# A forgetting-attention stage on one core: the row of least scores turned on TensorE instead of through DRAM, and the value products of a pair in another order

## The chip, the core and the metric

The kernel runs on one core of a Trainium2 chip. The metric is the device time of one execution in microseconds (us). TensorE (PE in the rows) multiplies; its weight loads are a row of their own (PEld). VectorE is DVE, ScalarE is ACT, GpSimd is POOL, and SyncE (SP) issues most of the DMAs. TensorE works at one of two clocks, 1.2 or 2.4 GHz; the profile prints the granted clock of a stretch as a share of the higher one.

## The reference, cut to what matters

The whole program is one decoder layer over 2048 tokens of width 1024: a combined input projection, three token mixers (attention, pooling, spatial gating), a gated merge with an output projection, and a mixture of 32 experts. The change touches only the attention, which has 8 heads of width 64:

```python
for blk in range(S // Q_BLOCK):
    ...
    s = jnp.einsum('bhqd,bhkd->bhqk', qb, kb).astype(jnp.float32) * scale
    s = s + c[:, :, q0:q1, None] - c[:, :, None, :q1]
    mask = (q0 + jnp.arange(Q_BLOCK))[:, None] >= jnp.arange(q1)[None, :]
    s = jnp.where(mask, s, -jnp.inf)
    p = jax.nn.softmax(s, axis=-1)
    outs.append(jnp.einsum('bhqk,bhkd->bhqd', p.astype(vb.dtype), vb))
```

The softmax needs each query's extreme score before the exponent is taken. The kernel works with negated scores, so it looks for the least one.

## The kernel before, in words

The function `attend` is one stage between the projection and the merge. A head's 2048 queries are 4 chunks of 512 (`CH`, `NCH` = 4), and the keys are 16 tiles of 128. Every product is split into rounded high and low parts to keep fp32 precision. The stage does three things per head, all of them interleaved in one loop over steps `t`:

- **Sweep.** For each tile of 128 queries (stationary) against up to 512 keys (moving), TensorE writes a piece of scores into one of two banks `a_ps`, and VectorE reduces it to a minimum per query (`reduce_piece`, L1199). A head has 40 pieces, two per step. When the last piece of a chunk is reduced, `set_least` (L1206) writes the chunk's 512 minima into `least_r`, one query per partition.
- **Score.** `score(t)` needs the same minima as a row: partition 96 (`ROW_M`) of `q_a`, multiplied by a row of -1 in `k_a`, so that the first product (L1113) already subtracts them. Keys are now on the partitions, and a step treats a pair of key tiles against a chunk of queries: four products (L1113 and L1114, twice), and two masks (L1117) on the diagonal.
- **Weigh.** ScalarE takes the exponent (`probs`, L1159) and its rounded copy `p_hi` (L1163), GpSimd the remainder `p_lo` (L1003), and `weigh(t)` accumulates six products with the values: for each of the two key tiles high by high (L1134), low by high (L1135), high by low (L1136).

The minima reach their row through DRAM: SyncE stores `least_r` (L1053, 4 bytes per query), waits until the store has landed, and loads the row into `q_a` (L1059). `score` waits for that load at a chunk's first step. After a chunk's last step ScalarE copies its output and row sums to `o_sb` (L1170), SyncE stores the sums (L1062) and loads them back onto 64 partitions (L1067), VectorE inverts them in four quarters (L1213) and scales (L1219), and SyncE stores the result (L1070).

A head has 20 steps (`PER_HEAD`), a chunk `c` has `2(c + 1)` of them, and the stage has 160. Sweeps run `LEAD` = 12 steps ahead of the scores. The order of work on each engine is written out by the loops: TensorE does, in step `t`, `score(t + 1)`, the sweep pieces `2(t + LEAD)` and `2(t + LEAD) + 1`, and `weigh(t - 1)`. A sweep piece needs its bank back, so it waits for the reduction of the piece two before. `sweep_end(n)` is the step in which the last piece of chunk `n` is reduced: for the fourth chunk of a head that is 5 steps before its first scores' step, for the first one 11. SyncE runs the same count of steps, with its waits in that order, and everything behind a wait on it is late with it.

## Time and profile before

| | us |
|---|---|
| median of 3 runs | 2892.64 (2892.48 to 2894.08) |
| the profiled execution's own time | 2893.51 |
| its span, first to last instruction | 2891.8 |
| projection and branches, up to the attention | about 1198 |
| attention | 1198 to 1803 |
| of that: scores, values and sweeps, first score product to last value product | 1237.9 to 1791.4 |
| merge and experts | from 1803 |

The times are positions in the profiled execution, counted from the start of its span. What lies outside the attention is not touched by the change, apart from line numbers. The stage starts when the engines leave the projection, and the merge starts when the last chunk's result is stored, so what the attention loses or gains goes into the total one to one.

### The profile page before, as it was taken

Reading aid. Unit: us, or ns where it says so; the run is one execution under the profiler, and the core shown is the slowest. Engines: PE = TensorE matmul, PEld = TensorE weight load, DVE = VectorE, ACT = ScalarE, POOL = GpSimd, SP = SyncE. Lnnn points to the kernel's source line nnn. Section 1 sums busy time; section 2 is a strip of 40 time slices with the busy share of each in tenths; the row PEclk is TensorE's granted clock in tenths of the full one; section 3 lists DMA queues with packets and bytes.
Section 4 is the critical chain, followed back from the end, with each engine's and each line's share of the span. In section 5 each row is a group of like instructions: output and inputs, shape, how many; then the busy total and the mean of one; then the engine's idle time right before and its main releaser. Section 6 shows DMA issues by size and latency. Waiting matters only on the chain. (4 is left out here: it accounts for less than half of the span.)

```text
span 2891.8 us, 37151 instructions
## 1 busy us (share of the span) xinstructions
PE 2596.8 (90%) x11850; PEld 2075.8 (72%) x11850; DVE 1455.3 (50%) x1795; ACT 1033.8 (36%) x1370; POOL 983.9 (34%) x562
## 2 busy tenths in 40 slices
PE   7999998999999999678888886899889948999995
PEld 5877776888888888555666664688778836777774
DVE  6367754432000000345555664677443368888984
ACT  6222221211111111045555554200021107888884
POOL 2211111111112112046666665344232223444443
PEclk9999999999999999779999998899989968999998
DMA  6233321112222222323344341877554329888884
GB/s 186 76 101 106 102 77 51 37 51 66 73 69 76 69 72 69 87 58 74 76 76 76 78 76 33 262 195 211 149 182 166 138 99 374 294 283 281 295 278 99
DMA packets 257136, 377.40 MB, mean 131 GB/s; under 512 B 40416, under 2 KB 157152, under 8 KB 248864
## 3 DMA queue, kind: packets, MB, share of 16 engines
q1 hardware_dynamic: 243520, 334.41, 37.4%
q0 software_dynamic: 13536, 41.96, 5.7%
q8 instruction: 45, 0.74, 0.1%
q14 instruction: 35, 0.29, 0.0%
HBM read 315.21 MB, written 112.46 MB: 148 GB/s over the span
## 5 line engine op out<-in xcount | busy, mean ns | idle before, releaser
L358 PE MATMUL p_main<-hT_hi,p_w_hi 128*128 128x512 f32 x1504 | 607.4, 404 | 0.0
L358 PE MATMUL p_main<-hT_hi,p_w_lo 128*128 128x512 f32 x1504 | 586.9, 390 | 0.0
L358 PE MATMUL p_main<-hT_lo,p_w_hi 128*128 128x512 f32 x1504 | 586.4, 390 | 0.0
L1003 POOL TENSOR_TENSOR at_p_lo<-at_probs,at_p_hi 128x1024 fp32r<-128x1024 f32 (+1 forms) x160 | 351.0, 2209 | 238.9 <-ACT at_p_hi L1163 237.1
L98 POOL TENSOR_TENSOR p_w_hi<-p_w_raw,ones_col 128x1024 fp32r<-128x1024 f32 x49 | 94.3, 1925 | 919.0 <-PE p_main L358 857.8
L358 PEld LDWEIGHTS p_main<-hT_hi,p_w_hi 128*128 128x128 f32 x1504 | 283.0, 188 | 67.1 <-issue 10.8
L358 PEld LDWEIGHTS p_main<-hT_lo,p_w_hi 128*128 128x128 f32 x1504 | 282.9, 188 | 67.0 <-issue 10.3
L358 PEld LDWEIGHTS p_main<-hT_hi,p_w_lo 128*128 128x128 f32 x1504 | 282.7, 188 | 59.9
L1199 DVE TENSOR_REDUCE at_least<-at_a 128x1 f32<-128x512 f32 (+2 forms) x320 | 178.4, 597 | 207.1 <-PE at_a L1094 194.7
L1159 ACT ACTIVATE at_probs<-at_st 128x1024 f32<-128x1024 f32 (+1 forms) x160 | 150.5, 941 | 265.3 <-PE at_st L1114 180.6
L2298 DVE TENSOR_TENSOR ex_in_lo<-ex_raw_in,ex_in_hi 128x1024 fp32r<-128x1024 f32 x184 | 216.8, 1221 | 47.2 <-ACT ex_in_hi L2227 47.1
L888 DVE COPY p_gate_bias_now<-p_gate_bias 128x1 f32 (+1 forms) x24 | 3.6, 153 | 470.4 <-ACT p_arena L669 470.4
L669 ACT ACTIVATE p_arena<-p_main,p_gate_bias_now 128x512 f32<-128x512 f32 x96 | 66.2, 689 | 450.0 <-PE p_main L358 450.0
L2227 ACT CAST ex_in_hi<-ex_raw_in 128x1024 fp32r x184 | 184.3, 1056 | 88.9 <-issue 47.6
L1113 PE MATMUL at_st<-at_q_a,at_k_a 97*128 97x512 f32 (+1 forms) x320 | 135.4, 423 | 73.4 <-issue 68.1
L1386 PE MATMUL me_ps<-me_y_hi,me_w_hi 128*128 128x512 f32 x384 | 151.2, 394 | 29.6 <-DVE me_y_lo L1440 28.2
L2170 PE MATMUL ex_ps_h<-ex_in_hi,ex_xT_hi 128*128 128x512 f32 x368 | 151.4, 411 | 11.5 <-DVE ex_xT_lo L2311 11.5
L1163 ACT CAST at_p_hi<-at_probs 128x1024 fp32r<-128x1024 f32 (+1 forms) x160 | 154.2, 964 | 5.1
L1094 PE MATMUL at_a<-at_k_a,at_q_a 66*128 66x512 f32 (+2 forms) x320 | 113.3, 420 | 45.8 <-DVE at_least L1199 30.4
L1386 PE MATMUL me_ps<-me_y_lo,me_w_hi 128*128 128x512 f32 x384 | 150.8, 393 | 0.0
L1386 PE MATMUL me_ps<-me_y_hi,me_w_lo 128*128 128x512 f32 x384 | 150.6, 392 | 0.0
L2170 PE MATMUL ex_ps_h<-ex_in_hi,ex_xT_lo 128*128 128x512 f32 x368 | 146.9, 399 | 0.0
(285 smaller groups left out, 5010.8 us busy)
## 6 DMA issues: line engine op xcount, KB each, us to landing
ex_raw_in<-in_w_dram SPq DMA_DIRECT2D x92, 1024.0 KB
ex_raw_out<-in_w_dram SPq DMA_DIRECT2D x46, 1024.0 KB
p_w_raw<-in_w_in_dram SPq DMA_DIRECT2D x49, 512.0 KB, 4.5
branch_gates<-p_arena SPq DMA_DIRECT2D x96, 256.0 KB, 2.1
me_gate<-branch_gates SPq DMA_DIRECT2D x32, 768.0 KB, 7.2
me_w_raw<-in_w_branch_dram SPq DMA_DIRECT2D x16, 768.0 KB, 9.4
me_y_lo<-branch_out SPq DMA_DIRECT2D x12, 1024.0 KB, 10.6
p_arena<-in_x_dram SPq DMA_DIRECT2D x16, 512.0 KB, 3.7
```

The lines of the kernel that those rows point to most:

```text
L98: pool.tensor_tensor(hi[:, :, :], raw[:, :, :], ones_col[:, 0:1, None].broadcast_to([P, KD, P]), ALU.mult).then_inc(weights["split_hi"], 1)
L358: m = nc.tensor.matmul(main[c][:, :], w[b][:, k, :], h[:, k, cols], start=(n == 0), stop=(n == 3 * KD - 1))
L1003: pool.tensor_tensor(p_lo[t % 3][:, :, left:CH], probs[t % 2][:, :, left:CH], p_hi[t % 3][:, :, left:CH], ALU.subtract).then_inc(low, 1)
L1094: m = nc.tensor.matmul(a_ps[n % 2][:, 0:width], q_a[b][0:HD + 2, i * P:(i + 1) * P], k_a[b][0:HD + 2, j * CH:j * CH + width], start=True, ...
L1113: nc.tensor.matmul(st_ps[t % 2][:, u, left:CH], k_a[b][0:KA, keys], q_a[b][0:KA, queries], start=True, stop=False)
L1159: nc.scalar.activation(probs[t % 2][:, :, left:CH], st_ps[t % 2][:, :, left:CH], ACT.Exp, scale=-1.0).then_inc(exped, 1)
L1163: nc.scalar.copy(p_hi[t % 3][:, :, left:CH], probs[t % 2][:, :, left:CH]).then_inc(high, 1)
L1199: dve.tensor_reduce(least[:, chunk % 2, i % TPC, j:j + 1], a_ps[n % 2][:, 0:width], AX.X, ALU.min).then_inc(reduced, 1)
L1386: m = nc.tensor.matmul(ps[bank][:, :], w[u][:, k, :], y[slot][:, k, :], start=(q == 0), stop=(q == 3 * BR_K - 1))
L2170: m = nc.tensor.matmul(h_ps[u][:, :], xs[u][:, k, :], ws[u][:, k, :], start=(n == 0), stop=(n == 3 * KD - 1))
L2227: nc.scalar.copy(in_hi[u][:, k, :].rearrange("p k (h n) -> p k h n", h=2), raw_piece(r, k)).then_inc(in_high, 1)
L2298: dve.tensor_tensor(in_lo[u][:, k, :].rearrange("p k (h n) -> p k h n", h=2), raw_piece(r, k), in_hi[u][:, k, :].rearrange("p k (h n) -> p ...
```

## The change

It replaces the trip through DRAM. `least_r` becomes a set of four 128 by 97 matrices, zero but for the last column, which holds the minima. TensorE multiplies each with the identity (`turn_least`, four products with 128 columns, into bank 0 of the sweep's two), so that partition 96 of the bank holds the row, and VectorE copies that partition's 512 numbers into `q_a` (`set_row`). Three further edits come with it. `LEAD` is 11. The first head's loads of `q_b`, `k_b` and `v_one` (20 DMAs) are issued by ScalarE and no longer by SyncE. A chunk's four reciprocals are spread over four steps instead of two, and its scaling and its store come later. The last edit is in `weigh`: the four products with `p_hi` come first, after a wait for `high` alone, and the two with `p_lo` last, after the wait for `low`.

```diff
-    LEAD = 12
+    LEAD = 11
...
-        least_r = sb("least_r", [P, 2, TPC], F32R)
+        least_r = sb("least_r", [P, TPC, KA], F32R)
...
 sync:
-                    if t == sweep_end(n) + 1:
-                        sp.wait_ge(least_set, n + 1)
-                        with nc.allow_non_contiguous_dma("one number per query"):
-                            sp.dma_start(scratch["least"][n // NCH, cols].rearrange("(t p) -> p t", p=P),
-                                         least_r[:, n % 2, :].bitcast(F32)).then_inc(least_stored, 16)
-                    if t == sweep_end(n) + 2:
-                        sp.wait_ge(least_stored, 16 * (n + 1))
-                        if n >= 2:
-                            sp.wait_ge(scored, first_step(*divmod(n - 2, NCH)) + 1)
-                        sp.dma_start(q_a[n // NCH % 2][ROW_M:KA, cols].bitcast(F32), scratch["least"][n // NCH:n // NCH + 1, cols]).then_inc(least_loaded[n % 2], 16)
...
 tensor:
+                for m in range(CHUNKS):
+                    if n == 2 * (sweep_end(m) + LEAD + 2):
+                        pe.wait_ge(row_set, m + 1)
...
+            def turn_least(n):
+
+                pe.wait_ge(least_set, n + 1)
+                pe.wait_ge(reduced, min(2 * (sweep_end(n) + LEAD + 2), PIECES) - 1)
+                for i in range(TPC):
+                    m = nc.tensor.matmul(a_ps[0][0:KA, i * P:(i + 1) * P], least_r[:, i, :], ident_r[:, :], start=True, stop=True)
+                m.then_inc(least_turned, 1)
...
+                for n in range(CHUNKS):
+                    if t == sweep_end(n) + 1:
+                        turn_least(n)
...
 vector:
+            def set_row(n):
+                h, c = divmod(n, NCH)
+                dve.wait_ge(least_turned, n + 1)
+                if h >= 2:
+                    dve.wait_ge(scored, (h - 1) * PER_HEAD)
+                dve.tensor_copy(q_a[h % 2][ROW_M:KA, c * CH:(c + 1) * CH], a_ps[0][ROW_M:KA, :]).then_inc(row_set, 1)
...
-                    if t == last_step(n) + 7:
-                        invert(n, (0, 1))
-                    if t == last_step(n) + 8:
-                        invert(n, (2, 3))
+                    if t == sweep_end(n) + 1:
+                        set_row(n)
+                    if last_step(n) + 7 <= t < last_step(n) + 11:
+                        invert(n, t - last_step(n) - 7)
+                    if t == last_step(n) + 11:
                         scale_out(n)
```

How the rows stand on the engines. On TensorE, in the first head, at the end of step 9 and the start of step 10, before the change (`at_a` are the sweep's banks, `at_st` the scores', `at_o` the values'):

```order
L1134 MATMUL at_o<-at_p_hi,at_v_one 65x512 [waits at_low]
L1135 MATMUL at_o<-at_p_hi,at_v_one 64x512
L1136 MATMUL at_o<-at_p_lo,at_v_one 65x512
L1134 MATMUL at_o<-at_p_hi,at_v_one 65x512
L1135 MATMUL at_o<-at_p_hi,at_v_one 64x512
L1136 MATMUL at_o<-at_p_lo,at_v_one 65x512
L1113 MATMUL at_st<-at_q_a,at_k_a 128x256 [waits at_exped]
L1114 MATMUL at_st<-at_q_b,at_k_b 128x256
L1117 MATMUL at_st<-at_wide,at_ident_r 128x128
L1113 MATMUL at_st<-at_q_a,at_k_a 128x256
L1114 MATMUL at_st<-at_q_b,at_k_b 128x256
L1117 MATMUL at_st<-at_wide,at_ident_r 128x256
```

And there after it:

```order
L1131 MATMUL at_o<-at_p_hi,at_v_one 64x512
L1136 MATMUL at_o<-at_p_lo,at_v_one 65x512 [waits at_low]
L1136 MATMUL at_o<-at_p_lo,at_v_one 65x512
L1095 MATMUL at_a<-at_ident_r,at_least_r 97x128 [waits at_reduced,at_least_set]
L1095 MATMUL at_a<-at_ident_r,at_least_r 97x128 x3
L1111 MATMUL at_st<-at_q_a,at_k_a 128x256 [waits at_exped]
L1112 MATMUL at_st<-at_q_b,at_k_b 128x256
L1115 MATMUL at_st<-at_wide,at_ident_r 128x128
L1111 MATMUL at_st<-at_q_a,at_k_a 128x256
L1112 MATMUL at_st<-at_q_b,at_k_b 128x256
L1115 MATMUL at_st<-at_wide,at_ident_r 128x256
L1084 MATMUL at_a<-at_k_a,at_q_a 128x384 [waits at_row_set,at_reduced]
```

The six value products stand in another order, four products `at_a<-at_ident_r,at_least_r` follow them, and the first sweep piece behind the next scores waits for `at_row_set` besides `at_reduced`.

On VectorE, in the third head, around the steps in which its fourth chunk's minima are complete, before (`at_least` is a piece's reduction, `at_least_r` is `set_least`, `at_y_sb` the scaling):

```order
L1213 RECIPROCAL at_sums<-at_sums 64x128 [waits at_sum_loaded1]
L1213 RECIPROCAL at_sums<-at_sums 64x128
L1199 TENSOR_REDUCE at_least<-at_a 128x1 [waits at_swept] x2
L1213 RECIPROCAL at_sums<-at_sums 64x128 x2
L1219 TENSOR_TENSOR at_y_sb<-at_o_sb,at_sums 64x512 [waits at_y_stored1,at_inverted]
L1206 TENSOR_REDUCE at_least_r<-at_least 128x4 [waits at_least_stored,at_reduced]
L1199 TENSOR_REDUCE at_least<-at_a 128x1 [waits at_swept] x2
L1213 RECIPROCAL at_sums<-at_sums 64x128 [waits at_sum_loaded2]
L1213 RECIPROCAL at_sums<-at_sums 64x128
L1199 TENSOR_REDUCE at_least<-at_a 128x1 [waits at_swept] x2
L1213 RECIPROCAL at_sums<-at_sums 64x128 x2
L1219 TENSOR_TENSOR at_y_sb<-at_o_sb,at_sums 64x512 [waits at_y_stored0,at_inverted]
```

And after:

```order
L1234 RECIPROCAL at_sums<-at_sums 64x128 [waits at_sum_loaded1]
L1214 TENSOR_REDUCE at_least<-at_a 128x1 [waits at_swept] x2
L1234 RECIPROCAL at_sums<-at_sums 64x128
L1214 TENSOR_REDUCE at_least<-at_a 128x1 [waits at_swept] x2
L1234 RECIPROCAL at_sums<-at_sums 64x128
L1234 RECIPROCAL at_sums<-at_sums 64x128 [waits at_sum_loaded2]
L1221 TENSOR_REDUCE at_least_r<-at_least 128x4 [waits at_reduced]
L1214 TENSOR_REDUCE at_least<-at_a 128x1 [waits at_swept] x2
L1234 RECIPROCAL at_sums<-at_sums 64x128 x2
L1228 CAST at_q_a<-at_a 1x512 [waits at_scored,at_least_turned]
L1214 TENSOR_REDUCE at_least<-at_a 128x1 [waits at_swept] x2
L1240 TENSOR_TENSOR at_y_sb<-at_o_sb,at_sums 64x512 [waits at_y_stored1,at_inverted1]
```

Pairs of reciprocals became single ones over twice the steps, so two chunks' reciprocals now meet in the steps around `at_least_r`, and `CAST at_q_a<-at_a`, which waits for TensorE, stands behind two of them.

On SyncE, in the first head, from the store of the second chunk's sums on, before:

```order
L1062 DMA row_sums<-at_o_sb 1x512 [waits at_o_copied]
L1053 DMA least<-at_least_r 128x4x1 [waits at_least_set]
L1024 DMA at_q_b<-qk_hi 64x512
L1025 DMA at_q_b<-qk_lo 64x512
L1067 DMA at_sums<-row_sums 64x512 [waits at_sum_stored]
L1059 DMA at_q_a<-least 1x512 [waits at_scored,at_least_stored]
L1031 DMA at_k_b<-qk_lo 64x512
L1032 DMA at_k_b<-qk_hi 64x512
L1053 DMA least<-at_least_r 128x4x1 [waits at_least_set]
L1024 DMA at_q_b<-qk_hi 64x512
```

And after:

```order
L1049 DMA row_sums<-at_o_sb 1x512 [waits at_o_copied]
L1024 DMA at_q_b<-qk_hi 64x512
L1025 DMA at_q_b<-qk_lo 64x512
L1054 DMA at_sums<-row_sums 64x512 [waits at_sum_stored]
L1031 DMA at_k_b<-qk_lo 64x512
L1032 DMA at_k_b<-qk_hi 64x512
```

The stores and loads of `least` are gone with their two waits; the order of the rest is kept but for the later store of the result.

## Rows read from the trace of the kernel before

**Rows 1.** Busy time by stretch: us, busy per engine (instructions), PEclk, DMA.

```profile
1198.00:1238.00 40.00, 14.30 (x34) 8.93 (x34) 27.03 (x37) 1.28 (x1) 1.22 (x4) 0.51 0.50 106
1238.00:1792.00 554.00, 460.46 (x2143) 333.35 (x2143) 317.15 (x483) 318.20 (x352) 351.02 (x160) 0.91 0.35 69
```

**Rows 2.** Waits in the attention: total us, times, longest.

```profile
DVE at_least L1199 <- PE at_a L1094: 194.7, 86, 10.7
...
PE at_st L1113 <- issue: 68.1, 14, 9.1
...
PE at_a L1094 <- DVE at_least L1199: 30.4, 35, 7.3
...
PE at_st L1113 <- DMA at_q_a<-least: 5.3, 1, 5.3
...
PE at_o L1134 <- POOL at_p_lo L1003: 2.3, 3, 1.2
```

**Rows 3.** Timeline of PE, around two of its long waits: start, us, [idle before].

```profile
1624.39 0.39 PE L1136 MATMUL at_o<-at_p_lo,at_v_one 128*65 128x512 f32 x1
1631.29 0.77 PE L1113 MATMUL at_st<-at_q_a,at_k_a 97*128 97x512 f32 x1 [6.52 <-issue]
...
1766.52 0.76 PE L1113 MATMUL at_st<-at_q_a,at_k_a 97*128 97x512 f32 x1 [8.02 <-issue]
```

**Rows 4.** Timeline of VectorE: the first reduction, and one `set_least`.

```profile
1217.08 0.27 DVE L1199 TENSOR_REDUCE at_least<-at_a 128x1 f32<-128x128 f32 x1
...
1619.54 0.15 DVE L1206 TENSOR_REDUCE at_least_r<-at_least 128x4 fp32r<-128x16 f32 x1
```

**Rows 5.** Timeline of SyncE's issues, before the same two waits.

```profile
1619.72 0.39 SPq L1053 DMA_DIRECT2D least<-at_least_r  x1
...
1627.87 0.22 SPq L1059 DMA_DIRECT2D at_q_a<-least  x1
...
1762.76 0.22 SPq L1059 DMA_DIRECT2D at_q_a<-least  x1
```

**Rows 6.** Timeline of PE: a wait for a reduction.

```profile
1664.39 0.92 PE L1094 MATMUL at_a<-at_k_a,at_q_a 66*128 66x512 f32 x2 [1.75 <-DVE at_least L1199]
```

**Rows 7.** Busy time in an undisturbed stretch, and in two behind waits.

```profile
1602.60:1624.50 21.90, 21.85 (x115) 16.03 (x113) 16.32 (x26) 16.99 (x20) 18.28 (x9) 1.00 0.48 118
...
1631.30:1635.90 4.60, 4.60 (x14) 3.38 (x15) 1.02 (x2) 2.07 (x2) 0.35 (x1) 0.53 0.20 9
1664.40:1669.00 4.60, 4.50 (x15) 3.33 (x16) 1.43 (x4) 1.30 (x3) 2.38 (x1) 0.71 0.36 87
```

**Rows 8.** Timeline of PE: the last early sweep piece, the first scores.

```profile
1231.83 0.80 PE L1094 MATMUL at_a<-at_k_a,at_q_a 66*128 66x512 f32 x1
1237.88 0.77 PE L1113 MATMUL at_st<-at_q_a,at_k_a 97*128 97x512 f32 x1 [5.25 <-DMA at_q_a<-least]
```

**Rows 9.** Groups by form in the attention: busy us, mean ns | idle before.

```profile
L1003 POOL TENSOR_TENSOR at_p_lo<-at_probs,at_p_hi 128x1024 fp32r<-128x1024 f32 x128 | 310.1, 2431 | 235.9 <-ACT at_p_hi L1163 234.0
L1199 DVE TENSOR_REDUCE at_least<-at_a 128x1 f32<-128x512 f32 x224 | 145.7, 677 | 194.9 <-PE at_a L1094 194.7
...
L1213 DVE RECIPROCAL at_sums<-at_sums 64x128 f32<-64x128 f32 x124 | 107.9, 909 | 32.3 <-DMA at_sums<-row_sums 32.3
...
L1219 DVE TENSOR_TENSOR at_y_sb<-at_o_sb,at_sums 64x512 f32<-64x512 f32 x31 | 48.2, 1554 | 1.1
```

**Rows 10.** Timeline of PE: products of 128 columns in a row with others.

```profile
1616.53 0.40 PE L1114 MATMUL at_st<-at_q_b,at_k_b 128*128 128x512 f32 x1
1616.77 0.23 PE L1094 MATMUL at_a<-at_k_a,at_q_a 66*128 66x128 f32 x1
1616.83 0.27 PE L1097 MATMUL at_a<-at_mask,at_ident_r 128*128 128x128 f32 x1
1616.94 0.33 PE L1094 MATMUL at_a<-at_k_a,at_q_a 66*128 66x256 f32 x1
```

**Rows 11.** Timeline of VectorE: a scaling with GpSimd at rest.

```profile
1799.42 0.68 DVE L1219 TENSOR_TENSOR at_y_sb<-at_o_sb,at_sums 64x512 f32<-64x512 f32 x1
```

62 lines of the change are left out of this document (35 added, 27 removed).

## The prediction

> **What bounds the kernel now.** I first cut the trace into stretches. The attention's core, from the first score product to the last value product, takes 554 us, with TensorE busy for 460 of them and VectorE, ScalarE and GpSimd for 317 to 351 [rows 1]. TensorE is the engine nearest to its bound, so its idle time is what can be won. The table of waits then says who is late. VectorE waits 194.7 us for TensorE, so it is mostly the one that is ahead. TensorE stands idle before L1113, a score product, for 68.1 us in 14 waits, whose releaser reads "issue", and 5.3 us in one more, which names the load of the `least` row [rows 2]. It also waits 30.4 us, 35 times, for a reduction, of which 7.3 us lie at the very start, where VectorE still fills its frames.
>
> "Issue" names nobody, so I read the long waits beside the queues. TensorE ends a product at 1624.39 and starts the next at 1631.29 [rows 3]. VectorE has the fourth chunk's minima ready at 1619.54 [rows 4]. SyncE issues their store at 1619.72, and the load into the row, which waits for the store to land, only at 1627.87, 8.2 us later; the scores start 3.4 us after that [rows 5]. Minima to row takes 11.8 us. A fourth chunk has four steps for it (`sweep_end` to the step that issues its scores), about 11 us by 14 products of 0.19 us (below) each, and a part of them is over when the minima are ready. `score` waits there for `low_loaded` too, but the last head, behind which no loads of a next head are issued, has the same wait: load at 1762.76, start at 1766.52, after 8.02 us idle [rows 3, 5]. So it is the trip through DRAM. It happens once in every head, and in the first head once more; five of the 14 waits are short ones, before third chunks.
>
> A wait costs more than itself. In 1602.6 to 1624.5 nothing waits, the granted clock is 1.00 (2.4 GHz), and 115 products take 21.85 us, 0.19 us each. In the 4.6 us behind the long wait the granted clock is 0.53, nearly all at 1.2 GHz, and 14 products take them: at 0.19 us they would take 2.7, so 1.9 us are lost again. Behind a wait of 1.75 us for a reduction [rows 6] the clock is 0.71, and 15 products lose 1.6 us of 4.5 [rows 7].
>
> **The change part by part**, against the profiled execution's 2893.5 us (the median of the runs is 0.9 us lower).
>
> *The stores and loads of `least` go.* Row ready for scores now takes a turn and a copy. The fourth chunk's minima are complete three steps before its scores are issued (four before, `LEAD` is one less), turned at the end of the next step, copied beside the scores behind that; the chunk's own scores come a step later. So all 14 waits go: 68.1 us. With them goes the slow clock behind them: 14 times about 1.9 us is 26 us.
>
> *The start.* The first scores wait 5.25 us for their row [rows 8]; gone. The sweep ahead is two pieces shorter, at 0.68 us each [rows 9] 1.4 us less. Against that, filling `least_r` (388 numbers per partition) stands ahead of the first reduction at 1217.08 [rows 4], some 0.3 us, and in the sweep ahead, where TensorE and VectorE alternate, two turns have nothing to hide behind: copy, next piece and two handovers, about 1.7 us each. Net 2.9 us gained. The 20 DMAs moved to ScalarE were off the path already, since the frames last until 1217.
>
> *The turns, 32 of four products on TensorE.* Products of 128 columns start 0.06 to 0.11 us before the next, where one of 512 takes 0.24 [rows 10]. Four take 0.24 to 0.44 us; I take 0.34, 11 us in all. The weights are 97 columns wide and are loaded beside the products, as the masks' are. The Trainium skill has another price: "VectorE: DVE Perf Modes", section "The three transpose paths", puts a 128 by 128 transpose on TensorE at 390 ns. By it, estimated, a turn would be 1.56 us and all turns 50 us. I stay with the rows, whose products are of this kernel.
>
> *The copy and its wait.* No row shows a copy from PSUM of one partition. The nearest is a reduction of 512 numbers from PSUM, 0.68 us; as an upper end I take the scaling's mean of 1.55 us, which is two SBUF inputs against GpSimd's work [rows 9] and takes 0.68 us with GpSimd at rest [rows 11]. I take 0.65. Behind a turn TensorE does a score step (four products, 0.93 us) and then waits for the copy before the next piece. Handover, copy and handover are about 1.0 us, so a copy that VectorE starts at once costs nothing. But it stands behind two reductions (1.3 us) and that step's reciprocals (0.91 us each [rows 9]). TensorE reaches the wait 2.7 us after its sweep pieces (values 1.39, turn 0.34, scores 0.93). VectorE is done after 2.1 us with no reciprocal ahead, 3.0 with one, 3.9 with two. A head has three copies behind one reciprocal and one, the fourth chunk's, behind two; the copy after that comes two steps later, with a scaling in between, about 1 us late. That is 0.3 + 0.3 + 1.2 + 1.0 = 2.8 us per head, 22 us in all, and 25 with a slow clock behind two of them. Of the 21 us of waits for reductions that the core has now, caused mainly by two pairs of reciprocals and a scaling in a row, spreading removes about half. Net 15 us lost.
>
> *Values with high parts first.* TensorE waits for `p_lo` 2.3 us in all [rows 2]. With four products ahead of that wait (0.93 us), 1.5 us go. This edit matters more once the long waits are gone: GpSimd needs 2.43 us for a pair [rows 9] in steps that will take 2.7 to 2.9, so it stays below TensorE.
>
> *Later scaling and store.* Its cover is three steps until `o_sb` is wanted again; the last chunk has the same chain as now. Nothing.
>
> Sum: 68.1 + 26 + 2.9 + 1.5 - 11 - 15 = 72.5 us gained, 2821. A count from the other side: the core's 2143 products at 0.19 us are 407 us; with 11 of turns, some 35 of waits and their slow clock, and what 0.19 misses where wide products are dense (a few per cent, 15 us) it comes to 468, 86 less than now. Between 2821 and 2807 I take 2817.
>
> **The rivals.**
> - *Short waits replace long ones (0.15).* 32 waits for the copy, each small, but behind 1.75 us idle the clock already fell [rows 6, 7]. If every row costs 1 us of wait and two in three also 1.6 us of slow clock, that is 66 us in place of my 25: 2858, up to 2885. The Trainium skill speaks for it: "TensorE: Matmul & The Clock Gate", section "A second HAM failure mode: psum-queue depth-cycling", has a TensorE that idles briefly between groups go back and forth between the clocks and lose throughput. Against it: the core has 34 short waits for reductions now, and they and all the long ones together leave the granted clock at 0.91 [rows 1].
> - *The turns cost far more (0.07).* With nothing overlapped, product (0.23 us [rows 10]) and weight load (0.16, 333.35 us for 2143 [rows 1]) four times over are 1.56 us, and 32 turns 50 us: 2856. By the Trainium skill's transposes above the time would be the same.
> - *All waits for reductions go too (0.10).* VectorE busy 317 of 554 us [rows 1] has room. Without the 25 us of copies and the 10 us that I leave of the other waits it is 2782, and 2770 with the slow clock behind those.
> - *Slower (0.04).* The copy queues behind GpSimd as the scaling does: a running `p_lo` has 2.43 us [rows 9]. With 2.4 us of wait and 1.9 of slow clock, 32 rows cost 138 us instead of 25: 2930. It turns the sign from 3 us per row (the other terms gain 97 us, over 32). Against it: the copy reads PSUM, and the reductions, which do so as well, keep 0.68 us beside a GpSimd at work. The Trainium skill agrees: "VectorE: DVE Perf Modes", section "Why PSUM operands drop a tier", keeps an operand in PSUM off the mode that takes both SBUF read ports.
> - *No change (0.02).* The long wait were really for `low_loaded` or another load. The last head speaks against it.
>
> **How the numbers follow.** My forecast, 2817 with its own range of 2792 to 2842, has 0.62. The range that should hold the time 8 times in 10 leaves out the slow rival, most of the first one and half of the lucky one: 2784 to 2856. A measurement of this kernel can tell 0.2% (5.8 us) from no change. Every case but the last two is faster: 0.94; within it 0.02; slower 0.04.
>
> **What the changed profile would show.** The waits "issue" before the score products' line gone but for crumbs, SyncE with no `least`; turns of about 0.35 us; copies of 0.6 to 0.7 us; waits of sweep pieces for the copy of 1 us at most on average, longest in the step behind a fourth chunk; heads of 58 to 61 us, where two in a row now take 135.2 (1631.29 to 1766.52 [rows 3]); the granted clock of the core at 0.96 or more from 0.91. I am wrong if copies last over 1 us, if each turn is followed by a fall of the clock, or if a new wait of several us stands before the scores.

## The result

Before took 2893.36 us and the changed kernel 2783.49 us (medians of four runs each, 2779.35 to 2787.8 after). The ratio is 0.9619, with a 95% interval of 0.9602 to 0.9635. The forecast was 2817, range 2784 to 2856: the direction was right, and the time lies 0.5 us under the range. 110 us were gained where the likeliest case had 76. The profiled execution took 2783.09 us, with a span of 2781.2 where before had 2891.8; the sums below compare the two spans, 110.6 us apart.

The busy time by stretch of the changed kernel comes first (columns as in [rows 1]): the lead, the attention's core, and one head of the core.

```profile
1198.00:1235.00 37.00, 14.70 (x39) 9.91 (x40) 27.04 (x38) 1.28 (x1) 1.22 (x4) 0.50 0.67 143
1235.00:1681.00 446.00, 434.58 (x2266) 325.33 (x2264) 324.14 (x516) 319.69 (x352) 348.11 (x160) 0.99 0.29 83
1570.70:1626.40 55.70, 54.41 (x290) 40.88 (x289) 41.98 (x69) 39.97 (x44) 43.42 (x21) 1.00 0.33 95
```

The core lasts 446 us where it lasted 554 [rows 1], and TensorE is busy for 434.58 of them at a granted clock of 0.99. From the first score's start to the last value product's end it is 445.7 us, 435.0 busy and 10.7 idle; before it was 553.6, 460.6 busy and 93.0 idle. So 82.3 us of the gain are idle time that went, and 25.6 are busy time, although 128 products were added. Heads take 57.7 us (the first), 55.7 (six of them) and 53.9 (the last, without a next head's sweep), where two in a row took 135.2 [rows 3]. The first score starts at 1234.6 instead of 1237.88 [rows 8], 3.3 us sooner. Behind the core nothing changed: TensorE's wait for the merge is 25.1 us, and was 24.8.

The waits of the changed kernel from the lead to the merge (total us, times, longest) answer to [rows 2].

```profile
DVE at_least L1214 <- PE at_a L1084: 94.4, 100, 1.7
...
PE at_a L1084 <- DVE at_q_a L1228: 9.1, 21, 0.9
PE at_a L1084 <- DVE at_least L1214: 6.4, 4, 5.3
...
PE at_o L1136 <- POOL at_p_lo L1003: 2.3, 4, 1.3
```

No score product waits any more. The copy (L1228) costs TensorE 9.1 us, 7.3 of them in the core. The reductions (L1214) cost it 6.4, all in the lead: in the core their 21 us are gone altogether. The groups by form tell what each new piece costs (busy us, mean ns | idle before):

```profile
L1228 DVE CAST at_q_a<-at_a 1x512 fp32r<-1x512 f32 x32 | 22.3, 697 | 4.6 <-PE at_a L1095 3.7
L1095 PE MATMUL at_a<-at_ident_r,at_least_r 128*97 128x128 f32 x128 | 16.7, 255 | 0.6 <-DVE at_least L1214 0.6
...
L1240 DVE TENSOR_TENSOR at_y_sb<-at_o_sb,at_sums 64x512 f32<-64x512 f32 x32 | 31.1, 973 | 0.2
```

A copy takes 0.70 us. A scaling now takes 0.97 us on average where it took 1.55 [rows 9]. The step behind a fourth chunk, which the forecast held for the worst, reads as follows on VectorE and then on TensorE.

```profile
1598.06 0.11 DVE L1221 TENSOR_REDUCE at_least_r<-at_least 128x4 fp32r<-128x16 f32 x1
1598.21 0.66 DVE L1214 TENSOR_REDUCE at_least<-at_a 128x1 f32<-128x128 f32 x2
1598.78 1.75 DVE L1234 RECIPROCAL at_sums<-at_sums 64x128 f32<-64x128 f32 x2
1600.56 0.70 DVE L1228 CAST at_q_a<-at_a 1x512 fp32r<-1x512 f32 x1
```

```profile
1599.62 0.48 PE L1095 MATMUL at_a<-at_ident_r,at_least_r 128*97 128x128 f32 x4
...
1601.41 0.41 PE L1084 MATMUL at_a<-at_k_a,at_q_a 66*128 66x384 f32 x1 [0.56 <-DVE at_q_a L1228]
```

The two pieces reduced ahead of the reciprocals are narrow ones there and take 0.66 us together, not 1.3. TensorE waits 0.56 us for the copy, and the granted clock behind it stays at 1.00 (below). In the core's other steps with a copy it waits 0.27 to 0.35 us or not at all; the longest waits for a copy, 0.88 us twice, lie in the lead.

### The profile page after: what moved, and what is told of

The parts are those of the page before. It is cut to its first block and busy times, and to the rows that moved or that the text cites. A ratio compares the mean times of both kernels' runs of the same rounds, so it can differ in the third digit from the quotient of the medians.

```text
span 2781.2 us, 37404 instructions
## 1 busy us (share of the span) xinstructions
PE 2565.4 (92%) x11978; PEld 2064.3 (74%) x11978; DVE 1462.1 (53%) x1828; ACT 1035.2 (37%) x1370; POOL 972.2 (35%) x562
## 5 line engine op out<-in xcount | busy, mean ns | idle before, releaser
L358 PEld LDWEIGHTS p_main<-hT_hi,p_w_hi 128*128 128x128 f32 x1504 | 282.9, 188 | 66.9 <-issue 10.7
L888 DVE COPY p_gate_bias_now<-p_gate_bias 128x1 f32 (+1 forms) x24 | 3.6, 153 | 470.4 <-ACT p_arena L669 470.4
L1214 DVE TENSOR_REDUCE at_least<-at_a 128x1 f32<-128x512 f32 (+2 forms) x320 | 180.9, 604 | 114.0 <-PE at_a L1084 94.4
L2192 PE MATMUL ex_ps_h<-ex_in_lo,ex_xT_hi 128*128 128x512 f32 x368 | 144.9, 394 | 0.0
L764 DVE RECIPROCAL p_arena<-p_arena 128x512 f32<-128x512 f32 x32 | 107.3, 3353 | 51.9 <-ACT p_arena L576 51.9
```

The costliest lines, as they stand in the source:

```text
L358: m = nc.tensor.matmul(main[c][:, :], w[b][:, k, :], h[:, k, cols], start=(n == 0), stop=(n == 3 * KD - 1))
L764: dve.reciprocal(work[4 + c % 2][:, 0:CH], work[2 + c % 2][:, 0:CH]).then_inc(inv_done, 1)
L1214: dve.tensor_reduce(least[:, chunk % 2, i % TPC, j:j + 1], a_ps[n % 2][:, 0:width], AX.X, ALU.min).then_inc(reduced, 1)
L2192: m = nc.tensor.matmul(h_ps[u][:, :], xs[u][:, k, :], ws[u][:, k, :], start=(n == 0), stop=(n == 3 * KD - 1))
```

## The experiments

Three explanations for the surplus stood against each other. **Theory:** the forecast priced the changed kernel as if its reciprocals were still in pairs. Spread over four steps they delay neither the copies nor the reductions, so the short waits go, and the slow clock behind them. **First rival:** the trip through DRAM was dearer than its 68.1 us of waits, and spreading is worth little. **Second rival:** the values' order or the moved loads gave more than 4 us. The variants were timed in four groups, each on another chip and beside the kernel before, whose median there was 2905, 2910, 2911 and 2897 us, against 2893 above. The changed kernel, run again in the last group, took 2786.97. So ratios are compared within a group. Times and spans of the variants are also compared directly, across chips; the trace of the kernel before is only the one with 2893 us, so a difference against it of under some 18 us in time may be the chip's in part.

**The values in the old order.** `e1_old_weigh`: the changed kernel with

```
-                pe.wait_ge(high, t + 1)
-                for u in range(2):
...
                 pe.wait_ge(low, t + 1)
                 for u in range(2):
...
+                    nc.tensor.matmul(o_ps[n % 2][0:HD + 1, left:CH], v_hi, hi, start=(k == 0), stop=False)
+                    nc.tensor.matmul(o_ps[n % 2][0:HD, left:CH], v_lo, hi, start=False, stop=False)
+                    m = nc.tensor.matmul(o_ps[n % 2][0:HD + 1, left:CH], v_hi, lo, start=False, stop=final)
```

> The changed kernel with the value products in the order of the kernel before (a wait for the low part ahead of all six). The changed kernel took 2783.5 us. Theory: GpSimd's 2.4 us per pair is below the 2.8 us of a step, so the low part is rarely late and the new order is worth little: 2784 to 2789, with waits for at_p_lo of 2 to 7 us in all. Rival: with TensorE never stopping, the low part is late in most short steps, and the order is what let the heads fall to 55.7 us: 2795 or more, heads of 57 us or more.

2783.24 us, ratio 0.9565 (0.9543 to 0.9587). TensorE waits 2.8 us in all for `p_lo` instead of 2.3. The order of the values is worth nothing that can be measured; GpSimd is ahead of TensorE in all heads but the last in both.

**The pairs back, the turn kept.** `e2_pairs`:

```
...
-                    if last_step(n) + 7 <= t < last_step(n) + 11:
-                        invert(n, t - last_step(n) - 7)
-                    if t == last_step(n) + 11:
+                    if t == last_step(n) + 7:
+                        invert(n, 0)
+                        invert(n, 1)
+                    if t == last_step(n) + 8:
+                        invert(n, 2)
+                        invert(n, 3)
                         scale_out(n)
```

> The changed kernel with the reciprocals in pairs over two steps, the scaling right behind the second pair, and the store two steps earlier, as before the change. Theory: the waits for reductions (21 us in the core before, under 1 us after) came from two pairs and a scaling in a row on VectorE, and spreading them removed those waits and the slow clock behind them: 2783 plus 20 to 35, 2803 to 2818, waits for reductions and copies of 20 to 30 us in all, granted clock of the core at 0.96 to 0.98. Rival: those waits went because of the DMA trip's removal (VectorE's waits for sums behind a blocked SyncE), and spreading did nothing: 2783 to 2788.

2848.26 us, ratio 0.9797 (0.9774 to 0.982): 61 to 65 us slower than the changed kernel, more than twice what I expected. This one edit gives back over half of the gain. Its core and the waits in it:

```profile
1235.00:1741.00 506.00, 467.32 (x2267) 342.23 (x2265) 342.69 (x517) 318.61 (x352) 354.52 (x160) 0.93 0.26 73
```

```profile
PE at_a L1084 <- DVE at_least L1214: 16.6, 20, 1.4
PE at_a L1084 <- DVE at_q_a L1228: 16.1, 7, 3.1
```

In all heads but the last there is a wait of 1.4 us for reductions and one of 2.2 us (3.1 in the first) for the copy. The kernel before has no copy to wait for, so these seven waits are new. The latter is made here, on VectorE and then TensorE:

```profile
1585.64 1.74 DVE L1234 RECIPROCAL at_sums<-at_sums 64x128 f32<-64x128 f32 x2
1587.41 0.68 DVE L1240 TENSOR_TENSOR at_y_sb<-at_o_sb,at_sums 64x512 f32<-64x512 f32 x1
1588.13 0.70 DVE L1228 CAST at_q_a<-at_a 1x512 fp32r<-1x512 f32 x1
```

```profile
1588.97 0.66 PE L1084 MATMUL at_a<-at_k_a,at_q_a 66*128 66x384 f32 x1 [2.16 <-DVE at_q_a L1228]
```

The idle time is 38.6 us, 28 more than in the changed kernel, but TensorE's busy time is also 32 us longer for the same products. Most of that is work at the slow clock (below).

**The trip kept, the reciprocals spread.** `f1_dram_spread` is the kernel before with `LEAD` 12, its `least` stored to DRAM and loaded as ever, and only this part of the change (with the later store of the result that goes with it):

```
...
-                    if t == last_step(n) + 7:
-                        invert(n, (0, 1))
-                    if t == last_step(n) + 8:
-                        invert(n, (2, 3))
+                    if last_step(n) + 7 <= t < last_step(n) + 11:
+                        invert(n, t - last_step(n) - 7)
+                    if t == last_step(n) + 11:
                         scale_out(n)
```

> The kernel before, with the trip through DRAM kept and LEAD 12, but the reciprocals of a chunk spread over four steps and the scaling and the store of y moved as in the change. Theory now held: the step of the forecast that failed is the count of what the reciprocals do to the reductions behind them; spread alone they take about 20 of the 30.4 us of TensorE's waits for VectorE's reductions away, and the slow clock behind those waits too. The fourteen long waits stay as they are. Then the time falls by 25 to 45 us, to 2848 to 2868 on a chip where the kernel before takes 2893 (ratio .984 to .991), and the waits for reductions fall below 15 us. Rival: the spreading is worth its waits at most half, as the forecast counted, or nothing beside the long waits: 2880 to 2893 (ratio above .995).

2854.04 us, ratio 0.9808 (0.978 to 0.9836), a little more than the theory had; the rival's 0.995 is excluded. Its core and TensorE's waits there:

```profile
1239.50:1751.00 511.50, 442.38 (x2143) 328.84 (x2143) 306.00 (x483) 317.80 (x352) 351.78 (x160) 0.92 0.34 74
```

```profile
PE at_st L1113 <- issue: 66.9, 16, 10.5
...
PE at_st L1113 <- DMA at_q_a<-least: 6.7, 1, 6.7
PE at_o L1134 <- POOL at_p_lo L1003: 2.0, 2, 1.2
```

The long waits stand as they were, 66.9 us for 68.1 [rows 2]. No wait for a reduction is left in the core, where the kernel before had

```profile
PE at_a L1094 <- DVE at_least L1199: 21.1, 27, 2.0
```

and the busy time fell from 460.6 to 442.4 us. So each half alone gives two per cent (0.9797 the turn, 0.9808 the spreading), and both together 3.8 or, beside the same runs of before, some 4.4 (0.9565 with the old order of values).

**More lead instead of a turn.** `e3_dram_lead15` is the kernel before with `LEAD = 15`, so that the trip has three more steps; `f2_dram_spread_lead15` adds the spreading.

> The kernel before with LEAD = 15 in place of 12 and nothing else: the row still goes through DRAM, but a fourth chunk has 7 steps for it, about 19 us, against a trip of 12. Theory: the long waits are the trip's latency against the lead, so they go without any turn on TensorE; what stays are the waits behind pairs of reciprocals, and three more steps of sweep ahead cost some 4 us: 2893 - 68 - 26 + 4, 2800 to 2812. Rival: SyncE, blocked by its two waits per chunk, is what is late, and loads and stores queued behind it keep TensorE waiting whatever the lead: above 2840.

> As the run before it, with LEAD 15, so that the trip through DRAM has three more steps to end in. If the only thing that the turn on TensorE brings is that no product waits for the least scores, this kernel comes to what the changed kernel takes: ratio .960 to .970 against the kernel before. Rival: the trip costs more than its own waits, because SyncE stands at it and the loads of the sums behind it come late, so that VectorE stands at them (52.4 us of such waits in the kernel with LEAD 15 and paired reciprocals, at .979): ratio .972 to .980, with waits of VectorE for row_sums above 30 us.

2848.46 us, ratio 0.9791 (0.977 to 0.9812), and 2843.6 us, ratio 0.976 (0.9732 to 0.9788). Both miss what the theories had, 2800 to 2812 and 0.960 to 0.970; it is the rivals' case, of a late SyncE, that came. The waits for the row shrink to one of 11.8 us in the first head, and in the second kernel to one of 11.9 us there and five of at most 2.2. The trip has another price, though. This is the second kernel's core:

```profile
DVE at_sums L1212 <- DMA at_sums<-row_sums: 74.9, 18, 8.9
PE at_a L1094 <- DVE at_least L1199: 38.1, 10, 7.1
PE at_st L1113 <- issue: 18.7, 6, 11.9
```

SyncE stands at the store's landing, the loads of the sums behind it on its queue come late, VectorE stands at the reciprocals, and TensorE at the reductions behind those, up to 7.1 us at a time. The kernel with pairs has 43.5 us of such waits on VectorE and these on TensorE:

```profile
PE at_a L1094 <- DVE at_least L1199: 41.4, 33, 4.8
```

The forecast took the trip's price as the 68.1 us and their slow clock alone. To see whether the queue's order is the cause, `g1_dram_reload_late` keeps all of that and lets SyncE do other things first:

```
...
-                    if t == sweep_end(n) + 2:
-                        sp.wait_ge(least_stored, 16 * (n + 1))
+                    if t == sweep_end(n) + 5:
+                        sp.wait_ge(least_stored[n % 2], 16 * (n // 2 + 1))
```

> The kernel before with LEAD 15 and spread reciprocals (.976), and SyncE's reload of the row moved from one step behind its store to four steps behind it, so that SyncE stands less at the store's landing and the loads of the sums behind it come sooner; the store has a counter for each buffer. Theory: of what the kernel with LEAD 15 lacks against the changed one (.957 on such a chip), most is VectorE standing at late sums (84 us) with one reduction wait of 4 to 7 us on TensorE in each head. Then the waits for row_sums fall below 40 us, TensorE's for reductions from 48.3 us below 20, and the ratio to .960 to .968. Rival: the element-wise stores delay the sums' own transfers wherever SyncE stands: ratio still above .972.

2817.03 us, ratio 0.968 (0.9658 to 0.9703). In the core VectorE waits 14.5 us for `row_sums` instead of 74.9, and TensorE not at all for reductions. (The reload moved by three steps, from one behind the store to four.) What is left are six waits for the row, now loaded late:

```profile
PE at_st L1113 <- issue: 34.7, 6, 11.4
```

The ratio is right at the edge of what the theory had, and the rival, that the stores themselves hold up the sums, falls. So most of what the trip still cost with more lead came from the place of the reload's wait in SyncE's list. The 34.7 us that are left, 11.4 of them in the first head, were not followed further; no kernel has the row on an issuing queue of its own.

**The turns.** `e4_turn_twice` has each turn's four products issued twice.

```
-                for i in range(TPC):
-                    m = nc.tensor.matmul(a_ps[0][0:KA, i * P:(i + 1) * P], least_r[:, i, :], ident_r[:, :], start=True, stop=True)
+                for i in range(2 * TPC):
+                    m = nc.tensor.matmul(a_ps[0][0:KA, i % TPC * P:(i % TPC + 1) * P], least_r[:, i % TPC, :], ident_r[:, :], start=True, stop=True)
```

> The changed kernel with every turn made twice (eight products in place of four, the same result). Theory: a turn is 0.32 us of a TensorE that is the bound, and what comes behind it is moved by as much: 32 x 0.32 is 10 us, 2790 to 2797. Rival: the turn hides in TensorE's slack or behind the wait for the copy: under 3 us. Other rival: a turn costs its full latency, some 1.5 us with weights: 2820 or more.

2789.06 us, ratio 0.9581 (0.956 to 0.9602), 1 us under what the theory had and above the rival's 3 us. TensorE's busy time in the core rises by 8.8 us (435.0 to 443.8), 0.28 us a turn, and its waits for the copy fall from 7.3 to 1.2, since the second turn lies where it waited. A first turn against none may cost more than a second one. The head of `g1_dram_reload_late` without turns and without waits and one with four turns and a single wait of 0.28 us (from `f7_both`, below), both at a clock of 1.00, are

```profile
1362.33:1414.53 52.20, 52.20 (x273) 39.64 (x272) 40.33 (x65) 39.88 (x44) 44.29 (x21) 1.00 0.49 101
```

```profile
1344.98:1399.68 54.70, 54.29 (x289) 40.89 (x288) 41.56 (x69) 39.96 (x44) 43.28 (x21) 1.00 0.34 98
```

2.09 us of busy time for four turns are 0.52 us each, 16.7 us for 32. The sixteen products take 1.31 us of it by their starts; the rest lies in the products around them. (The two kernels also differ in the values' order and in `LEAD`, which leave a head the same other products.) For this change the turns lie between 8.8 and 16.7 us; I take the latter below, since it is a first turn against none.

**The copies.** `e5_copy_twice` has each copy made twice, and `e6_copy_first` has it put ahead of the reciprocals in VectorE's list (its lines are those of `h1_pairs_copy_first`, below).

```
+                dve.tensor_copy(q_a[h % 2][ROW_M:KA, c * CH:(c + 1) * CH], a_ps[0][ROW_M:KA, :]).then_inc(row_twice, 1)
+                dve.wait_ge(row_twice, n + 1)
                 dve.tensor_copy(q_a[h % 2][ROW_M:KA, c * CH:(c + 1) * CH], a_ps[0][ROW_M:KA, :]).then_inc(row_set, 1)
```

> The changed kernel with each copy of the turned row made twice, one behind the other (32 more copies of 0.70 us, plus a wait between them). It measures what the copy costs where it is seen, and whether the clock falls behind waits between the 0.56 us that left it at 1.00 and the 1.4 us behind which it fell. TensorE waits for the copy 9.1 us now; with 0.7 us more at each, 24 of 32 seen, it waits 22 to 32 us. Theory (each fall of the clock costs some 2 us of work at half speed, whatever the length of the wait): if the 8 waits at a fourth chunk, then 1.3 us, bring it down, the time rises by 13 to 20 us of waits and 10 to 20 us of slow clock, to 25 to 40 us (ratio .965 to .970); if they don't, by 13 to 20 us (ratio .961 to .964). Rival: the wait is hidden as the forecast's other side had it: under 8 us.

> The changed kernel with the copy of the turned row put ahead of the reductions and reciprocals of its step on VectorE's list where the data allow it (ahead of the reciprocals and of the least scores of the next chunk). TensorE's waits for the copy take 9.1 us in the changed kernel, most of them (0.56 of 1.2 us a head) where two reciprocals stand ahead of the copy. If those are what is left, the waits fall to 4 to 7 us and the time by 3 to 8 us (ratio to the kernel before lower by .001 to .003 than the changed kernel's). Rival: the waits only move to the reductions behind: no difference above 2 us.

2810.38 us, ratio 0.965 (0.9628 to 0.9672), and 2779.63 us, ratio 0.9539 (0.9512 to 0.9567). Doubling costs 27 us against 2783.5: the waits for the copy rise from 7.3 to 27.4 us in the core, longest 1.3, and the busy time by 5. The time is in the range of the expectation's first case, 25 to 40 us, but not by its sum: the waits took 20 us, as much as it had at most, and the slow clock under 3 (table below) where it had 10 to 20, since behind the 1.3 us at a fourth chunk the clock falls in some heads only. With the copy first the waits for it are gone, the idle time of the core falls from 10.7 to 4.7 us, and six heads take 54.6 to 54.7 us.

**A price for a fall of the clock.** `h1_pairs_copy_first` is `e2_pairs` with the copy ahead of the pair, as in `e6_copy_first`; it takes one of the two waits of a head away. `h2_changed_again` is the changed kernel itself.

```
+                for n in range(CHUNKS):
+                    if t == sweep_end(n) + 1:
+                        set_row(n)
                 for n in range(CHUNKS):
                     if t == sweep_end(n):
                         set_least(n)
-                    if t == sweep_end(n) + 1:
-                        set_row(n)
```

> The changed kernel with paired reciprocals (2848.3, ratio .9797), and there the copy of the turned row ahead of the pair, of the scaling and of the next least scores. With pairs TensorE has two waits above a microsecond in each head, 2.16 us for the copy behind the fourth chunk and 1.43 for reductions at another step, and the granted clock falls behind each; the work then takes some 2 us more. Theory (the cost of a wait is its length and a fall of the clock of some 2 us): the first of the two goes with its fall, 16 us of waits and 14 to 16 of slow clock, and the second stays: 2814 to 2824, ratio .968 to .972, heads 60.5 to 61.5 us. Rival one: the pair ahead of the reductions is what costs, and the wait moves there: above 2835. Rival two: the clock falls as often as before, whatever waits are left: 2830 to 2835.

> The changed kernel itself, on the chip and beside the run of the kernel before that the other kernels had. Kernels near to it gave ratios of .9564 to .9574 there, where the comparison on record gives .9619. If the difference lies in the chip's time of the kernel before (2905 to 2911 against 2893), this gives .955 to .959, with 2780 to 2787 us.

2820.92 us, 27 less than with the pairs alone, inside the theory's 2814 to 2824. Its ratio, 0.9748 (0.9719 to 0.9777), misses what I wrote, because the kernel before took 2897 us in this group and 2905 in the other. The changed kernel had 2786.97 us, ratio 0.9624 (0.96 to 0.9648), as on record and not 0.955 to 0.959. So what differs from group to group is mostly the kernel before. The idle time fell from 38.6 to 27.6 us, less than the 16 expected, because the waits for reductions rose from 16.6 to 21.4 (a part of rival one). The busy time fell by 13.6, from 467.3 to 453.7.

What the slow clock costs can be read apart from the rest: over windows of 1 us across the core, busy time multiplied by what the granted clock lacks to 1.00 is the work lost. What is left of the busy time is its length at full clock. In us, for the core:

| kernel | core | idle | lost to the clock | busy at full clock |
|---|---|---|---|---|
| before | 553.6 | 93.0 | 35.6 | 424.9 |
| trip, spread (`f1`) | 511.3 | 68.9 | 27.9 | 414.5 |
| trip, pairs, more lead (`e3`) | 499.0 | 57.8 | 16.9 | 424.3 |
| trip, spread, more lead (`f2`) | 499.9 | 61.0 | 23.4 | 415.5 |
| late reload (`g1`) | 467.6 | 38.2 | 17.1 | 412.3 |
| turn, pairs (`e2`) | 505.9 | 38.6 | 31.6 | 435.7 |
| turn, pairs, copy first (`h1`) | 481.4 | 27.6 | 12.6 | 441.1 |
| turn, spread, copy twice (`e5`) | 470.4 | 30.5 | 8.2 | 431.7 |
| the changed kernel | 445.7 | 10.7 | 5.6 | 429.4 |
| turn, spread, copy first (`e6`) | 438.8 | 4.7 | 5.5 | 428.6 |

Three things stand in it. First, against the kernel before, `f1` loses 8 us less to the clock, `e2` 4 and the changed kernel 30 (the 4 and the 8 are small enough for the chip to have a part in them). The 4 us are not what it is worth to take the long waits away: `e2` also has the new waits of 2.2 us for the copy. `e3`, where the long waits go by more lead and the pairs stay, loses 19 us less, and `h1`, the turn with pairs and no wait for the copy, 23. Second, `h1` and `e5` have some three quarters of the idle time of `e2` and less than half of its slow clock, so the sum of the waits sets no price; theory and rival one each held in a part, and `h1` lost 19 us less to the clock than `e2`. Third, waits for reductions go with a longer busy time even at full clock: the 27 of before, the 33 of `e3` and the 27 of `h1` come with 10 to 13 us more than the kernels without them (`f1` and `g1`; the changed kernel), 0.3 to 0.5 us each, and the 29 waits for the copy in `e5` with only 2. That the waits are the cause was not tested apart from the pairs that make them. The ends of products are modelled in the trace, so a part of a short wait may be booked as busy; which part was not tested.

The windows behind single waits: in `e2_pairs` behind 1.43 us, 2.17, 2.15 and 1.42, in `f1_dram_spread` behind 1.02, in `g1_dram_reload_late` behind 6.85, in `e5_copy_twice` behind 1.28 in one head and 1.29 in the next, and in the changed kernel around the 0.56.

```profile
1304.25:1308.85 4.60, 4.57 (x15) 3.16 (x16) 2.42 (x5) 1.38 (x2) 2.74 (x2) 0.63 0.49 137
1333.70:1338.30 4.60, 4.60 (x23) 3.43 (x24) 2.21 (x5) 1.39 (x2) 0.44 (x1) 1.00 0.68 194
...
1524.10:1528.70 4.60, 4.60 (x13) 3.21 (x14) 1.41 (x3) 0.00 (x0) 0.45 (x1) 0.50 0.74 199
1559.50:1564.10 4.60, 4.53 (x16) 3.29 (x17) 2.54 (x5) 1.42 (x2) 2.79 (x2) 0.66 0.47 137
```

```profile
1391.34:1395.90 4.56, 4.56 (x24) 3.67 (x25) 1.66 (x3) 2.81 (x3) 2.07 (x2) 1.00 0.47 145
```

```profile
1509.25:1513.85 4.60, 4.60 (x11) 3.18 (x12) 2.09 (x3) 2.07 (x2) 0.34 (x1) 0.50 0.67 148
```

```profile
1445.95:1450.60 4.65, 4.65 (x15) 3.29 (x16) 2.63 (x5) 0.01 (x1) 1.68 (x2) 0.63 0.16 41
1506.18:1510.80 4.62, 4.62 (x24) 3.45 (x25) 3.82 (x8) 1.40 (x2) 1.70 (x2) 1.00 0.20 40
```

```profile
1600.00:1604.60 4.60, 4.04 (x23) 3.11 (x22) 3.91 (x6) 1.37 (x4) 3.63 (x2) 1.00 0.18 54
```

Behind the long wait and behind most of those of 2.2 us the clock falls to 0.50; behind waits of 1.3 to 2.2 us it falls in some heads and not in others; behind 1.02 and 0.56 us it stayed. Two heads of `h1_pairs_copy_first` with the same waits, one without a fall and one with a fall behind its 1.42 us, give the price:

```profile
1354.60:1414.40 59.80, 56.25 (x290) 40.66 (x289) 45.27 (x69) 39.89 (x44) 44.40 (x21) 1.00 0.32 89
1414.40:1475.60 61.20, 57.71 (x289) 42.06 (x288) 45.17 (x69) 39.88 (x44) 44.34 (x21) 0.97 0.31 87
```

One fall costs 1.4 to 1.5 us there, and the same in `e5_copy_twice` (heads of 60.2 and 58.7). Behind the long waits, at 0.50 for all 4.6 us, it is 2.3.

The kernel before can be read in the same way. Behind its nine waits of 4.8 to 9.1 us for the row the clock is 0.50 to 0.63, and some 19 of its 35.6 us are lost there; behind six of its eight waits of 1.2 to 2.0 us for reductions some 9 are; and some 3 before the first long wait. Behind its five short waits for the row, before third chunks, the clock stays at 1.00. Two of them, of 1.09 and 1.11 us:

```profile
1743.22:1747.80 4.58, 4.58 (x24) 3.67 (x25) 1.66 (x3) 2.82 (x3) 1.75 (x2) 1.00 0.18 61
1472.57:1477.20 4.63, 4.63 (x25) 3.72 (x26) 1.70 (x3) 2.86 (x3) 1.63 (x2) 1.00 0.49 161
```

The Trainium skill, "TensorE: Matmul & The Clock Gate", section "A second HAM failure mode: psum-queue depth-cycling", has such short idle stretches between groups of products bring the clock down again and again: `e2_pairs`, at 0.93 over its core, agrees, and the changed kernel, at 0.99 with 19 waits of at most 0.6 us for its copies, shows a stream of short waits without it.

**The start, and the best of it.** `f6_frames_pool` has GpSimd set the edges of the second buffers in place of VectorE, `g2_sync_start` has the first head's loads of low parts and values back on SyncE, and `f7_both` joins `f6_frames_pool` and `e6_copy_first`.

```
+            for b in range(1, 2):
+                pool.memset(q_a[b][HD:KA, :].bitcast(F32), 0.0).then_inc(edges_set[b], 1)
...
+                pool.memset(v_one[b][:, :, 2 * HD:2 * HD + 1].bitcast(F32), 1.0).then_inc(edges_set[b], 1)
...
-            for b in range(2):
+            for b in range(1):
                 dve.memset(q_a[b][HD:KA, :].bitcast(F32), 0.0).then_inc(edges_set[b], 1)
```

> The changed kernel with the memsets of the second buffer's edges (the 0, 1 and -1 rows of q_a, k_a and v_one) done by GpSimd, which idles at that time, in place of VectorE. VectorE spends about 8.6 us on them ahead of its first reduction, and TensorE waits 5.3 us for that one. If VectorE sets the lead's end, the first score comes 4 to 8 us sooner and the time falls by 4 to 8 us. Rival: the loads of the first chunk's parts or TensorE at its slow clock set the lead's end: under 2 us.

> The changed kernel with the first head's loads of low parts and values issued by SyncE between those of the sweep, as in the kernel before, instead of by ScalarE. It prices the part of the change that moved them. The forecast gave the whole start 2.9 us, 3.3 us are measured. If the loads for the sweep come late behind the others, TensorE's first sweep pieces wait longer and the first score comes 3 to 8 us later: time up by 3 to 8 us. Rival: the lead is set by VectorE's memsets and reductions and by the turn: within 1.5 us.

> The changed kernel with the copy ahead of the reciprocals and of the next least scores (2779.6 alone, ratio .9539) and the second buffer's edges set by GpSimd (2783.0 alone, .9564). Their gains in the profile lie in different places: the copy's waits in each head (1 us a head) and the first head (3 us) with the first score 2.3 us sooner. If they add, the core from the first score to the last value product takes 436 us and the time is 2773 to 2778 (ratio .951 to .953). Rival: the first head's gain was the same one in both: 2778 to 2781.

2783.01 us, ratio 0.9564 (0.9538 to 0.9589); 2787.83 us, ratio 0.9574 (0.9547 to 0.96); 2774.71 us, ratio 0.9534 (0.9511 to 0.9556). With the edges on GpSimd the first score starts at 1232.2, 2.4 us sooner, but the time doesn't show it. TensorE still waits, now for a load:

```profile
PE at_a L1084 <- DMA at_k_a<-cum_parts: 16.3, 1, 16.3
```

(the changed kernel's row; in `f6_frames_pool` it is 19.2 us in two waits). Moving the 20 loads is worth at most the 4 us between 2783.5 and 2787.8 and perhaps nothing, as the spread of the runs is as large. The last kernel, `f7_both`, beats both: it takes 9 us less than the changed one, on another chip, inside the 2773 to 2778 expected. Its core takes 438.8 us as that of `e6_copy_first` does, so the gain is the copy's place and about 2 us of the start. The 3 us in the first head that I had given to `f6_frames_pool` were not its own: `g2_sync_start` has them (55.0 us) and `f7_both` has not (57.4). They are slow clock at the core's start: 2.3 and 1.9 us are lost to it in `g2_sync_start` and `f6_frames_pool`, 5.6 and 5.5 in the changed kernel and `f7_both`, nearly all in the first 12 us. Why it rises sooner in two of the four was not looked into.

## Why the prediction missed

By its own steps, in spans. The forecast's 72.5 us against the 110.6 measured:

| step | forecast | measured | from |
|---|---|---|---|
| the stores and loads of `least` go | 68.1 | 68.1 | no such wait left |
| slow clock, in the core | 26 | 30 | 35.6 us lost before, 5.6 after |
| start | 2.9 | 3.3 | first score 1237.9, now 1234.6 |
| turns | -11 | -9 to -17 | `e4_turn_twice`; head against head |
| the copy and its wait | -15 | +14 | 21.1 us of reductions' waits gone, 7.3 of copies' come |
| busy time behind reductions' waits | none | 10 to 13 | before against `f1` and `g1` |
| values with high parts first | 1.5 | 0 | `e1_old_weigh` |

With -17 for the turns and 12 for the busy time behind reductions' waits, the right column sums to 110. That is no proof of these two: both are read against `g1_dram_reload_late` or `f1_dram_spread`, and only their sum, -5 us of busy time at full clock, is between the two kernels of the change.

**The step that failed is "The copy and its wait".** It took 25 us for the copies and left 10 of the 21 us of waits for reductions; 7.3 and none were measured. Two things were wrong in it. The two reductions ahead of a fourth chunk's copy were priced as wide ones (1.3 us), and they are narrow (0.66 us), so that TensorE waits 0.56 us there instead of 1.2; behind the copy after that, where 1.0 us was forecast, it waits 0.27 to 0.35. And the waits for reductions were put down mainly to the pairs of reciprocals and the scaling, but only half of them was let go when these were spread; `f1_dram_spread` shows that all go. What I had priced was nearly the kernel of `e2_pairs`: 25 us of copies and 10 of reductions forecast, 16.1 and 16.6 measured there. VectorE had room for it, busy for 317 of 554 us [rows 1], and the rival that said so, "all waits for reductions go too", had 0.10 and 2770 to 2782. It was the case that came, at 2783.5, though not in every term: 7.3 us of waits for copies stay, and dearer turns stand against the busy time that went. Beside it, the sum had no term for what these waits add to TensorE's busy time at full clock, some 12 us.

**The clock came out near its size by luck.** 26 us were forecast and 30 measured. The forecast had 14 falls of 1.9 us, one behind each wait before scores. In the trace of before only nine of these waits bring the clock down, for some 19 us; the five short ones don't. What made up the difference is the slow clock behind the waits for reductions, some 9 us, which the sum left out since it let these waits stay by half. And the 19 us come only if no new wait of some 2 us takes the long ones' place: in `e2_pairs` one does, and 31.6 of the 35.6 us are still lost. The rival "short waits replace long ones", 2858, is what happens with the pairs kept (2848). Where that rival speaks of 34 short waits for reductions in the core, there are 27; eight of the 35 of [rows 2] lie ahead of it.

**What held.** The long waits were the trip through DRAM and went with it. Copies take 0.70 us (0.65 taken, and the scaling's 1.55 excluded). The clock of the core is 0.99, at least 0.96 was said. The waits for the copy are under 1 us, and in the core longest behind a fourth chunk. Nothing is lost to the later scaling. At full clock the turns took 0.31 to 0.37 us from their start to the next product, with 0.34 forecast, and cost 0.28 to 0.52 by busy time. The Trainium skill's other price, 390 ns for a transpose on TensorE ("VectorE: DVE Perf Modes", section "The three transpose paths"), would by estimate be 1.56 us a turn; it is not borne out here, where the four products of a turn start 0.08 us apart. The heads, at 53.9 to 57.7 us, fell below the 58 to 61 that I gave.

**What stays open.** How much of the 16.7 us between heads with and without turns is the turns' own was not separated from the products around them. Why the kernel before varies between 2893 and 2911 us from group to group, where the changed one has 2783 and 2787, was not looked into; the gain moves with it, and is 110 us in each of the two comparisons in which the changed kernel itself ran, where `e1_old_weigh` and `f6_frames_pool`, which are close to it, gained 122 and 127 in two others. Nor was it seen why the same wait brings the clock down in one head and not in the next.

## What to carry to other kernels

Price a wait on TensorE by its length and by a fall of the clock, 1.4 to 2.3 us here, and see which waits are left and which are new: one of 1.3 to 2.2 us can bring a fall as one of 7 does. Taking the long ones away gave 4 us of slow clock where new waits of 2.2 us came in their place, 19 and 23 where none did, and 30 when the waits for reductions went as well. When a change spreads a lump of work on an engine with room (here pairs of reciprocals, 1.75 us), work out the waits anew with the spread lump instead of scaling the old ones, and read which shapes stand in the step: that the pieces ahead of the copy were narrow was in the program's order to be seen.

## What the runs showed of the hardware

The granted clock fell to 0.50 to 0.66 in the 4.6 us read behind some waits of 1.3 to 2.2 us, and stayed at 1.00 behind others of the same length in the same kernel (in `e2_pairs` it was 1.00 behind 2.17 us and 0.50 behind 2.15). It stayed at 1.00 behind five waits of 0.2 to 1.6 us in the kernel before and fell to 0.50 to 0.63 behind its nine of 4.8 to 9.1 us. With 27 short waits for reductions TensorE's busy time at full clock was some 12 us longer than without them, with 29 for the copy 2 us. A fp32r copy of one partition by 512 numbers from PSUM took VectorE 0.70 us, 0.696 to 0.698 in all 32 of the changed kernel, beside a GpSimd busy for 348 of 446 us. The wait for the landing of a row of 512 minima in DRAM also held up the other loads that the same engine had to issue behind it: 74.9 us of VectorE's waits, 14.5 when the reload was issued three steps later.
